# The out projection's eight pieces in TensorE's order of the mixers

**Profiler page.** The page is one execution under the profiler, slowest core; times in us unless marked ns, Lnnn a source line. Parts: engine busy times, 40 slices in busy tenths (PEclk is TensorE's granted clock), DMA queues, the critical chain, the costliest instruction groups (busy, mean ns, idle before and its releaser), DMA issues. The chain is left out here.

```text
span 3530.7 us, 71154 instructions
## 1 busy us (share of the span) xinstructions
PE 3410.0 (97%) x28420; PEld 2625.3 (74%) x28420; DVE 2024.0 (57%) x4975; ACT 1633.1 (46%) x3711; POOL 726.5 (21%) x964
## 2 busy tenths in 40 slices
PE   5999999997999999999999999999999999999999
PEld 5888888875666666578778887777887677766676
DVE  6433444446777777434788788666685444444442
ACT  2332333324455555313677666777763333333341
POOL 0200000004555444300000000111110323233320
PEclk9999999997999999999999999999999999999999
DMA  9111111134222222241111115333334555566553
GB/s 286 56 55 49 55 55 55 60 111 139 76 100 90 78 78 78 92 135 49 51 56 63 54 53 175 117 117 118 105 105 181 182 205 187 208 219 213 207 186 123
DMA packets 190427, 407.96 MB, mean 116 GB/s; under 512 B 38832, under 2 KB 126912, under 8 KB 170048
## 3 DMA queue, kind: packets, MB, share of 16 engines
q1 hardware_dynamic: 181712, 394.65, 32.1%
q0 software_dynamic: 2016, 7.34, 0.5%
q10 hardware_dynamic: 6416, 2.08, 0.3%
HBM read 292.87 MB, written 111.15 MB: 114 GB/s over the span
## 5 line engine op out<-in xcount | busy, mean ns | idle before, releaser
L3108 ACT ACTIVATE at_pT<-at_bank 128x512 f32<-128x512 f32 (+3 forms) x320 | 156.1, 531 | 517.3 <-PE at_bank L2961 517.1
L2244 PEld LDWEIGHTS p_bank<-p_hT,w_in_rest 128*128 128x128 f32 x3072 | 345.4, 192 | 14.0 <-issue 12.4
L2244 PE MATMUL p_bank<-p_hT,w_in_rest 128*128 128x128 f32 x3072 | 349.9, 276 | 1.3 <-DVE p_st L2528 1.3
L2365 ACT ACTIVATE p_r<-p_acc,p_mid 128x384 f32<-128x384 f32 (+13 forms) x224 | 292.9, 1308 | 59.9 <-DVE p_acc L2555 55.6
L2235 PE MATMUL p_bank<-arena,p_hT 128*128 128x512 f32 (+2 forms) x768 | 242.1, 467 | 1.3 <-ACT p_hT L2359 1.3
L3129 DVE CUSTOM_DVE_ANT_0 at_s<-at_bank,at_bias 128x512 f32<-128x512 f32 (+3 forms) x304 | 170.7, 614 | 125.1 <-PE at_bank L2948 124.4
L2425 ACT ACTIVATE p_r<-p_bank,ahead_rows 128x512 f32<-128x512 f32 (+3 forms) x304 | 168.1, 635 | 156.0 <-PE p_bank L2338 144.0
L2543 DVE SCALAR_TENSOR_TENSOR p_acc<-p_r,ahead_rows,p_acc 128x512 f32<-128x512 f32 (+3 forms) x266 | 172.5, 702 | 101.8 <-ACT p_r L2425 99.4
L2326 PE MATMUL p_bank<-p_hTg,arena 128*128 128x256 f32 x1024 | 226.7, 381 | 1.7 <-ACT arena L2387 1.7
L2326 PE MATMUL p_bank<-p_hTg,w_in_rest 128*128 128x256 f32 x1024 | 228.2, 381 | 0.0
L2326 PEld LDWEIGHTS p_bank<-p_hTg,w_in_rest 128*128 128x128 f32 x1024 | 192.7, 190 | 42.0 <-issue 15.9
(11 more groups left out here) (530 smaller groups left out, 7066.5 us busy)
## 6 DMA issues: line engine op xcount, KB each, us to landing
arena<-combined SPq DMA_DIRECT2D x98, 1024.0 KB, 4.9
arena<-stage SPq DMA_DIRECT2D x15, 1856.0 KB, 7.5
at_rest<-stage SPq DMA_DIRECT2D x16, 1280.0 KB, 8.5
stage<-p_st SPq DMA_DIRECT2D x16, 1216.0 KB, 4.3
stage<-p_st SPq DMA_DIRECT2D x32, 512.0 KB, 3.3
stage<-x_or_pr SPq DMA_DIRECT2D x128, 128.0 KB, 1.8
combined<-p_hT SPq DMA_DIRECT2D x16, 896.0 KB, 4.2
p_ada<-in_ada_w SPq DMA_DIRECT2D x12, 1024.0 KB, 7.7
```

Source lines behind the costliest of these rows:

```text
L2244: last = mm(bank[:, m * P:(m + 1) * P], weights(k, c + m * P, c + (m + 1) * P), hTs[:, n % 2, k, :], start=(k == 0), stop=(k == KD - 1))
L2365: ch.link(f(flat(r[:, :, :])[:, 0:L], acc[:, slot.buf_a, 0:L], ACT.Sign, scale=-1.0, bias=m, accum_out=tally[:, 0:1]))
L3108: f(flat(pT[:, g, at // P:(at + wide) // P, :]), TURNED[j % 2][:, 0:wide], ACT.Copy).then_inc(S["pT_taken"], 1)
```

**Old kernel.**

- median of 3 runs: 3529.77 us
- profiled execution, its own time: 3532.45 us
- its span in the profile: 3530.7 us
- TensorE (PE) busy, whole span: 3410.0 us, 97%
- VectorE (DVE), ScalarE (ACT), GpSimd (POOL) busy: 57%, 46%, 21%
- one steady step of the mixers, from a `dense(o, 2)` to the next (1099.94 to 1141.41 us): 41.5 us
- PE busy from 1100.00 to 1141.50 us, granted clock: 41.16 us, 1.00
- the out projection's pieces from 880 to 1490 us, PE busy: 241.4 us
- all waits of PE there that the profile lists, 880 to 1490 us: 8.4 us

**Task.**

```python
def _hybrid_layer(x, ...):
    ...
    attn = attn * jax.nn.silu(ag)                 # (T, 512)
    ...
    rwkv = rwkv * jax.nn.silu(rg)                 # (T, 256)
    gla = _gla_mixer(...) * jax.nn.silu(gg)       # (T, 256)
    y = jnp.concatenate([attn, rwkv, gla], axis=-1) @ w_out      # (T, 1024) @ (1024, 1024)
    return x + gate[:, None] * _rmsnorm(y, g_post)
```

**Patch.** Only TensorE's order changes. Piece 0 goes from before `key_values(a)` to piece 1, after `start_inverse(a)`; piece 2 from before `XY_products(a, 1)` to piece 3, after it; piece 4 from before `Z(a, 5)` to piece 5, after `turn_ke(a)`; piece 7 from behind `update_and_weights(a)` to piece 6, ahead of it. Every function and the other engines' lists stay.

```diff
                     if valid(a):
                         grams(a)
                         scores(a, 0)
-                    if valid(o):
-                        dense(o, 0)
                     if valid(a):
                         key_values(a)
...
                         scores(a, 1)
                         start_inverse(a)
                     if valid(o):
+                        dense(o, 0)
                         dense(o, 1)
                     if valid(a):
                         Z(a, 1)
                         gla_round(a, 0)
-                    if valid(o):
-                        dense(o, 2)
                     if valid(a):
                         XY_products(a, 1)
                     if valid(o):
+                        dense(o, 2)
                         dense(o, 3)
...
                         XY_products(a, 4)
-                    if valid(o):
-                        dense(o, 4)
                     if valid(a):
                         Z(a, 5)
                         turn_ke(a)
                     if valid(o):
+                        dense(o, 4)
                         dense(o, 5)
                     if valid(a):
                         last_Y(a)
                         gla_out(a)
                     if valid(o):
                         dense(o, 6)
+                        dense(o, 7)
                     if valid(a):
                         update_and_weights(a)
-                    if valid(o):
-                        dense(o, 7)
```

**Estimate beforehand.** TensorE was taken to set the pace, idle some 0.4 us of a 41.5 us step. Terms 0.67 + 0.2 + 0.7 made 1.6 us a step, about 22 us over 14 steps: 3552 us, range 3538 to 3564 us.

**After the run.** The edit cost 0.70% of the run time.

| | before | after |
|---|---|---|
| median | 3530.36 us (4 runs, 3528.87 to 3531.80) | 3554.84 us (4 runs, 3553.36 to 3557.17) |
| ratio, 95% interval | 1 | 1.0070 (1.0057 to 1.0082) |
| span in the profile | 3530.7 us | 3552.1 us |
| granted TensorE clock, whole span | 0.988 | 0.989 |
| first to last `turn_ke` of the 14 full steps (13 distances) | 912.78 to 1451.20 us: 41.42 us a step | 912.31 to 1472.68 us: 43.11 us a step |

The change costs 24.5 us by the medians; the prediction was 3552 us with a range of 3538 to 3564 us. Full steps are the 14 in which all three tiles are at work. From the `turn_ke` of the first to that of the last there are 13 distances, each with eight pieces and a granted clock of 1.00 in every kernel here: 538.42 us before and 560.37 us after, so 21.95 us, 1.69 us a step, lie there; 14 times 1.69 us is 23.7 us. The two spans differ by 21.4 us.

A forecast was written before the change was run, and what follows sets the result against it.

The forecast's parts named there:

- That Z(5) would wait: Z(5), right behind XY(4), waits 0.87 us for VectorE's join; net of the switch saving +0.67 us a step.
- That grams would slip: With piece 7 ahead of update_and_weights, ScalarE's weights start about 1.7 us later and grams slip by about 0.7 us.
- That key_values would wait about 0.4 us: key_values, right behind the scores, waits about 0.4 us for VectorE's two gram copies; net +0.2 us a step.
- That pieces 2 and 3 would gain nothing: Merging pieces 2 and 3 counts as zero, since the turned probabilities already wait for ScalarE there.
- The saving of a pair: A merged pair saves about 0.2 us of switching between small products: 0 with 1, 2 with 3, 4 with 5.
- The sum: Waits at Z(5), key_values and grams together: 1.6 us a step, about 22 us over 14 steps, giving 3552 us.
- The strongest way to the other side: VectorE and ScalarE hide the waits; only three pairs' switches count: 8 us less, 3521 us; chance of faster 0.08.

**Why the prediction was right.**

**Main cause.** The change takes pieces away from where they covered copies of other engines, and TensorE, which before was busy for 41.16 us of a steady step of 41.5 us, waits there instead: a step grows by 1.69 us. Two places bring nearly all of it: with pieces 4 and 5 alone put together the kernel took 3543.32 us, with 6 and 7 alone 3542.81 us, with the two other pairs alone 3533.46 us, against 3531.1 us before. The differences, 12.2, 11.7 and 2.4 us, add up to 26.3 us, and the whole change cost 24.5 us: within the spread of the runs, the places are independent. The traces show it more sharply: each of these kernels lengthens its own stretch of the step by as much as the whole change does (0.74, 0.75 and 0.19 us) and leaves the two other stretches as they were, within 0.01 us.

**That Z(5) would wait.** Z(5) is the fifth product of the ladder that inverts the RWKV chunk, and needs VectorE's addition after XY(4), the product before it; piece 4 stood between the two. The prediction took the wait, 0.87 us, from a step of the kernel before in which no tile is in the out projection, so that it stands uncovered there already. It is 0.87 us in every full step after. Net of the saving the prediction counted 0.67 us; the stretch grew by 0.74 us.

**That grams would slip.** The grams are products of X4, a tile that ScalarE copies after TensorE has turned it; in ScalarE's list this copy stands behind the RWKV weights and the squares of the out projection, and piece 7 now delays the weights. The prediction laid that list end to end from the later start of the weights: weights 1.1 us, squares 0.58, turned X4 1.08, so the turned X4 ready 0.7 us later than grams needed them. The stretch grew by 0.75 us, and shows as two waits, 0.45 us of grams and 0.20 us of the state products for the weights, which the prediction did not name. Putting the squares ahead of the weights on ScalarE took the 0.45 us away: the 13 distances between full steps came to 6.11 us less, and the median was 3546.62 us in place of 3554.84. So the order of ScalarE's list is the cause of that part.

**That key_values would wait about 0.4 us.** These products need VectorE's copies of the grams, and piece 0 stood ahead of them. They wait 0.32 us; net it was to be 0.2 us and the stretch grew by 0.19 us.

**That pieces 2 and 3 would gain nothing.** The stretch from Z(1) to the next XY(4) has a mean of 18.51 us against 18.50. The reason given, that the turned probabilities wait for ScalarE either way, is borne out: their waits were 4.1 us before and 6.3 us after. It is not the whole of it: with pieces 0 to 3 alone moved those waits fell to 2.4 us, and XY(1), which lost piece 2 ahead of it, took up 1.6 us of waiting for its own copy.

**The saving of a pair.** The prediction put it at 0.2 us where both neighbours were small products. Pieces 0 and 1 each took 1.91 us from their start to the next run's when apart (1133.32 to 1135.23, 1138.01 to 1139.92), and together 3.63 us (1146.69 to 1150.32): 0.19 us saved. The Trainium skill, "TensorEngine Tiling (Array Packing)", section Key Properties, says that changing the tiling mode drains TensorE; it gives no time. The trace is in line with that, one entry to the full array from products on 64 rows and one exit fewer and 0.19 us less, but it shows the time alone and not a drain. At pieces 4 and 5 the wait of 0.87 us became a growth of 0.74 us, so 0.13 us was given back there.

**The sum.** 0.67 + 0.2 + 0.7 was rounded to 1.6 us a step and 22 us in 14 steps; the steps grew by 1.69 us, 23.7 us in 14, and the medians differ by 24.5 us. Every term is within 0.1 us of what its stretch shows. The strongest way to the other side, that the other engines would hide the waits once their inputs came earlier, did not happen. Their inputs at two of the places do not come earlier at all: the join of XY(4) can't begin before XY(4) has ended, and the weights begin later, behind piece 7.

**What to carry to other kernels.**

On an engine that is nearly always busy, work that waits for nobody is worth most between an operation and the one that needs another engine's copy of its result; moving it away costs as much of the copy's time as nothing else covers, moving it together saves only a switch, here 0.87 us against 0.19. Look in the trace for a place where the filler is missing already, as in the first steps of a pipeline: it shows the uncovered wait before anything is changed. And when work moves ahead of an operation, follow the list of the engine that takes its result up: what stands behind it in that list moves too, as the squares and the turned X4 did here.

**What the runs showed of the hardware beyond that.**

The granted clock is 1.00 from 1060.69 to 1405.00 us after, although TensorE now waits some 2.2 us in each step there (40.75 us busy of the 43.00 from 1103.69 to 1146.69 us). Ahead of the full steps it moves between its two levels, 1.2 and 2.4 GHz, and not at the same time in each kernel: from 875 to 880 us it was 0.50 after and 1.00 before. That stretch lies ahead of the 13 distances compared above, in which the clock is 1.00 in either kernel; what it adds to the whole time was not isolated.
